# Attention epilogue on ScalarE, a longer gate lookahead and a new order of first loads in a decoder block

**Profile.** The page is one execution under the profiler, slowest core; times in us unless marked ns, Lnnn a source line. Parts: engine busy times, 40 slices in busy tenths (PEclk is TensorE's granted clock), DMA queues, the critical chain, the costliest instruction groups (busy, mean ns, idle before and its releaser), DMA issues.

```text
span 1209.1 us, 19601 instructions; the slowest of 8 cores (1191.6 to 1209.1 us)
## 1 busy us (share of the span) xinstructions
PE 1036.7 (86%) x6644; PEld 562.2 (46%) x6644; DVE 641.0 (53%) x1298; ACT 394.7 (33%) x675; POOL 360.6 (30%) x417
## 2 busy tenths in 40 slices
PE   0199897978968777786998999999988999999996
PEld 0054453544534433332443444444387844444886
DVE  4484768677686344553555874334334554433335
ACT  1362554544535413242443401111144121111121
POOL 1132647565386330000000911111057221111013
PEclk9999998999989887898999999999999999999998
DMA  8974441612224332226844034767539656659155
GB/s 284 294 157 52 74 106 56 118 53 60 82 56 57 47 44 22 31 43 101 188 44 126 14 36 48 86 76 88 65 49 114 124 105 84 88 70 133 22 77 140
DMA packets 126401, 106.24 MB, mean 88 GB/s; under 512 B 38496, under 2 KB 111456, under 8 KB 126304
## 3 DMA queue, kind: packets, MB, share of 16 engines
q0 software_dynamic: 104832, 48.24, 34.8%
q1 hardware_dynamic: 21472, 56.75, 15.6%
HBM read 140.62 MB, written 8.39 MB: 123 GB/s over the span
## 4 chain that ended last, share of the span: by engine, by line
PE 64%; DVE 10%; DMA 9%; issue 7%; POOL 3%; SPq 3%; ACT 3%; DVEq 0%; POOLq 0%; ACTq 0%
PE ps L674 12%; PE ps L678 12%; PE ps L691 7%; PE ps L467 5%; PE ps L611 4%; PE ps L529 4%; PE ps L474 3%; PE ps L482 3%; DMA mem<-w_ffn_out 3%; PE ps L507 3%; PE ps L422 3%; PE ps L562 2%; PE ps L652 2%; DMA mem<-w_ffn_in 2%; PE ps L627 2%
## 5 line engine op out<-in xcount | busy, mean ns | idle before, releaser
L761 ACT ACTIVATE mem<-ps 128x1024 bf16<-128x1024 f32 (+1 forms) x144 | 140.4, 977 | 154.1 <-PE ps L507 153.6
L674 PE MATMUL ps<-mem 128*128 128x512 bf16 x704 | 167.1, 380 | 4.2 <-DMA mem<-w_ffn_in 4.2
L678 PE MATMUL ps<-mem 128*128 128x512 bf16 x704 | 167.2, 381 | 0.0
L691 PE MATMUL ps<-mem 128*128 128x256 bf16 x1408 | 155.8, 273 | 10.3 <-DMA mem<-w_ffn_out 8.2
L691 PEld LDWEIGHTS ps<-mem 128*128 128x128 bf16 x1408 | 137.1, 98 | 27.6 <-issue 11.9
L1183 DVE SCALAR_TENSOR_TENSOR mem<-mem,ps 128x512 f32<-128x512 f32 x88 | 60.5, 688 | 156.1 <-ACT mem L842 156.1
L842 ACT ACTIVATE mem<-ps 128x512 f32<-128x512 f32 x88 | 52.5, 597 | 271.7 <-PE ps L674 271.7
L529 PE MATMUL ps<-mem 128*128 128x129 bf16 x1088 | 89.4, 227 | 27.8 <-DVE mem L990 23.8
L674 PEld LDWEIGHTS ps<-mem 128*128 128x128 bf16 x704 | 68.8, 98 | 87.8 <-issue 5.9
L678 PEld LDWEIGHTS ps<-mem 128*128 128x128 bf16 x704 | 69.2, 98 | 84.0 <-issue 1.7
L529 PEld LDWEIGHTS ps<-mem 128*128 128x128 bf16 x1088 | 75.5, 101 | 65.0 <-issue 37.2
(11 more groups left out here) (131 smaller groups left out, 1461.2 us busy)
## 6 DMA issues: line engine op xcount, KB each, us to landing
mem<-w_ffn_in POOLq DMA_DIRECT2D x44, 512.0 KB, 9.0
mem<-x SPq DMA_DIRECT2D x32, 512.0 KB, 12.6
mem<-w_adaT SPq DMA_DIRECT2D x32, 512.0 KB, 4.0
mem<-w_ffn_out POOLq DMA_DIRECT2D x8, 1408.0 KB, 17.3
mem<-w_adaT SPq DMA_DIRECT2D x8, 1024.0 KB, 19.9
mem<-w_in POOLq DMA_DIRECT2D x32, 256.0 KB, 7.2
out<-mem SPq DMA_DIRECT2D x64, 128.0 KB, 2.2
mem<-mem SPq DMA_DIRECT2D x128, 32.0 KB, 1.9
```

The lines of the kernel that those rows point to most:

```text
L674: I = e.matmul(bank(ba), lhsT=w[:, kc, fi * 128:(fi + 1) * 128], rhs=H2T[:, kc, sl], start=(kc == 0), stop=(kc == 7))
L678: I = e.matmul(bank(bu), lhsT=w[:, kc, 256 + fi * 128:256 + (fi + 1) * 128], rhs=H2T[:, kc, sl], start=(kc == 0), stop=(kc == 7))
L691: I = e.matmul(bank(b)[:, 0:256], lhsT=ACTT[f][:, t * 128:(t + 1) * 128], rhs=WO[k % 2][:, f, :], start=(f == 0), stop=(f == NF - 1))
L761: e.activation(out=PT[g % 4][:, :, 0:n], in_=two_banks(g)[:, :, 0:n], func=AF.Exp, scale=0.125).then_inc(ac_p.sem, ac_p.up(g))
```

**Timings so far.**

| | before |
|---|---|
| time, median of 3 runs | 1207.12 us (1205.12 to 1212.46) |
| profiled execution: its own time, its span | 1210.64 us, 1209.1 us |
| spans of the eight cores | 1191.6 to 1209.1 us |
| busy TensorE, VectorE, ScalarE, GpSimd | 1036.7, 641.0, 394.7, 360.6 us |
| first matmul behind the transposes on the chain that ended last | at 57.01 us |

**Reference program.**

```python
h = rmsnorm(x, norm1_g) * (1.0 + sc1) + sh1              # sh1, sc1, gt1, ... = silu(c) @ w_ada + b_ada
q, k, v, glu, gates = split(h @ w_in)                     # 512, 512, 512, 1024, 2048 columns
# differential attention, 4 heads; causal, with a relative position bias
w = softmax(q1 @ k1.T / 8 + bias) - lam * softmax(q2 @ k2.T / 8 + bias)
a = rmsnorm(w @ v, attn_sub_g) * 0.8                      # per head and query, over 128 columns
a = a.reshape(s, 512) @ w_o_attn
# convolution branch: 31 taps, depthwise, causal
u = u_lin * sigmoid(u_gate)                               # from glu
u = silu(layernorm(conv(u) + conv_b))
cv = u @ w_o_conv + b_o_conv
y = sigmoid(g_attn) * a + sigmoid(g_conv) * cv
x = x + gt1 * (y @ w_out)
h2 = rmsnorm(x, norm2_g) * (1.0 + sc2) + sh2
fg, fu = split(h2 @ w_ffn_in)                             # 2 x 2816 columns
x = x + gt2 * ((silu(fg) * fu) @ w_ffn_out)
return rmsnorm(x, final_g)                                # s = 2048 rows, 1024 columns
```

**Modification.** At a chunk's end one ScalarE instruction copies both banks (`oS`), VectorE combines, ScalarE squares and sums, GpSimd takes the power alone, and VectorE scales (`attn_norm`, seven slots behind the chunk's end); the transposes go from seven to nine slots behind. The later columns of `ada` move within each head to slots 12, 15, ..., 33; each head keeps its filler units as they were. The gate stages run four units ahead instead of two, the ring of gate tanhs has three buffers instead of two, and the layernorm has two `ln_zp` buffers, ScalarE's part one iteration and VectorE's product two tiles behind; it starts at iteration 8 instead of 5. The output projection waits for the quarter of y that it reads. At the start four tiles of x come first, then w_ada, then the rest of x, then the bias table and lambda; the value weights are loaded without a wait; the work on the bias and on lambda stands behind the first norm.

```diff
-TAIL = {g + 7: k for g, k in CHUNK_END.items()}
-NSLOT = NS + 12
-ADA2 = {4 * i + 3: 16 + i for i in range(32)}
+TAIL = {g + 9: k for g, k in CHUNK_END.items()}
+NSLOT = NS + 14
+ADA2 = {36 * (i // 8) + 12 + 3 * (i % 8): 16 + i for i in range(32)}
...
-        ta_ring = [V(o_TMP + (8 + 2 * i) * KB, F32, 512) for i in range(2)]
+        ta_ring = [V(o_TMP + i * KB, F32, 512) for i in (8, 10, 14)]
...
-        ln_zp = V(o_TMP + 16 * KB, F32, 512)
+        ln_zp = THF
...
-        LN_AT = {5 + (i * 3) // 2: i for i in range(17)}
-        GT_AT = {6: 0, 8: 1, 10: 2, 12: 3, 14: 4}
+        LN_AT = {8 + i * 4 // 3: i for i in range(18)}
+        GT_AT = {7: 0, 9: 1, 11: 2, 13: 3, 15: 4}
...
                 if p == 0:
-                    claim(4, ac_o1, k)
-                    claim(5, dv_o2, k)
+                    claim(4, ac_o, k)
+                    claim(5, ac_o, k)
...
-                if it + 2 < 32:
-                    gate_a(it + 2)
+                if it + 4 < 32:
+                    gate_a(it + 4)
...
-            q.wait_ge(dv_y, dv_y.at('c', 7, 3))
             for t in range(NT):
+                q.wait_ge(dv_y, dv_y.at('c', 7, t // 4))
...
-                    e.copy(out=o1s[k % 3], in_=o_bank(4)).then_inc(ac_o1.sem, ac_o1.up(k))
+                        q.wait_ge(dv_ant, dv_ant.at(k - 3))
+                        q.wait_ge(ac_sq, ac_sq.at(k - 3))
+                    e.copy(out=oS[k % 3], in_=ps[:, 2048:3072].rearrange("p (s c) -> p s c", c=256)[:, :, 0:129]).then_inc(
+                        ac_o.sem, ac_o.up(k))
...
+                if g - 4 in CHUNK_END:
+                    k = CHUNK_END[g - 4]
+                    q.wait_ge(dv_d, dv_d.at(k))
+                    for s_ in range(2):
+                        I = e.activation(out=oS[k % 3][:, 2 + s_, 0:128], in_=oS[k % 3][:, s_, 0:128], func=AF.Square,
+                                         accum_out=epi[k % 3][3][:, s_:s_ + 1])
+                    I.then_inc(ac_sq.sem, ac_sq.up(k))
...
-                if g:
-                    q.wait_ge(dv_u2, dv_u2.at(g - 1))
+                if g >= 2:
+                    q.wait_ge(dv_u2, dv_u2.at(g - 2))
...
-                if it >= 2:
-                    q.wait_ge(dv_y, dv_y.at('a', *GA[it - 2]))
+                if it >= 3:
+                    q.wait_ge(dv_y, dv_y.at('a', *GA[it - 3]))
...
-                if LN_AT.get(it, 16) < 16:
-                    ln_act(LN_AT[it])
+                if LN_AT.get(it - 1, 16) < 16:
+                    ln_act(LN_AT[it - 1])
...
-                if g >= 1:
-                    k = g - 1
+                if g >= 2:
+                    k = g - 2
                     q.wait_ge(ac_ln, ac_ln.at(k))
...
-            load_x(0)
...
-            load_x(1)
+            for t in range(4):
+                load_x(t)
             for w in range(8):
                 e.dma_start(out=WADA[w], in_=wada_d[2 * w:2 * w + 2].rearrange("a p k -> p a k")).then_inc(
                     d_wa[w].sem, d_wa[w].up(by=16))
-            load_x(2)
-            load_x(3)
+            for t in range(4, NT):
+                load_x(t)
```

More of the change, by code:

```diff
@@ L219, in program @@
         po_set, po_rs, po_step = sig("po_set"), sig("po_rs"), sig("po_step")
-        po_xs, po_wb, po_ant, po_cs = sig("po_xs"), sig("po_wb"), sig("po_ant"), sig("po_cs")
+        po_xs, po_wb, po_pw, po_cs = sig("po_xs"), sig("po_wb"), sig("po_pw"), sig("po_cs")
         pe_gt, pe_tr, pe_v = sig("pe_gt"), sig("pe_tr"), sig("pe_v")
@@ L227, in program @@
         ac_c, ac_ss, ac_ht = sig("ac_c"), sig("ac_ss"), sig("ac_ht")
-        ac_lam, ac_eb, ac_glu, ac_p, ac_o1 = sig("ac_lam"), sig("ac_eb"), sig("ac_glu"), sig("ac_p"), sig("ac_o1")
+        ac_lam, ac_eb, ac_glu, ac_p, ac_o = sig("ac_lam"), sig("ac_eb"), sig("ac_glu"), sig("ac_p"), sig("ac_o")
+        ac_sq = sig("ac_sq")
         ac_ln, ac_var, ac_gate, ac_ff = sig("ac_ln"), sig("ac_var"), sig("ac_gate"), sig("ac_ff")
@@ L233, in program @@
                                                           sig("dv_v"), sig("dv_ht"), sig("dv_xs"))
-        dv_q, dv_u, dv_p, dv_o2, dv_m, dv_an = (sig("dv_q"), sig("dv_u"), sig("dv_p"), sig("dv_o2"), sig("dv_m"),
-                                               sig("dv_an"))
+        dv_q, dv_u, dv_p, dv_d, dv_ant, dv_an = (sig("dv_q"), sig("dv_u"), sig("dv_p"), sig("dv_d"), sig("dv_ant"),
+                                                sig("dv_an"))
         dv_conv, dv_ln, dv_u2, dv_y = sig("dv_conv"), sig("dv_ln"), sig("dv_u2"), sig("dv_y")
@@ L323, in program @@
         th_c = V(o_V, F32, 1024)
-        lamr = V(o_V + 4096, F32, 256)
-        lamt = V(o_V + 5120, F32, 128)
+        lamr = V(o_TMP + 16 * KB, F32, 256)
+        lamt = V(o_TMP + 17 * KB, F32, 128)
         junk_a = V(o_WB, BF16, 1024)
@@ L340, in program @@
         WIN = [V(o_WIN + i * 8192, BF16, 8, 512) for i in range(2)]
[L341 to L348, removed]
+        oS = [V(o_TMP + i * 2080, F32, 4, 129) for i in range(3)]
+        ant = [V(o_TMP + 6240 + i * 512, BF16, 2, 128) for i in range(3)]
         gluT = [V(o_TMP + 8 * KB + i * 2048, F32, 512) for i in range(2)]
@@ L364, in program @@
         ln_xn = [V(o_TMP + (4 + 2 * i) * KB, F32, 512) for i in range(2)]
-        ta_ring = [V(o_TMP + (8 + 2 * i) * KB, F32, 512) for i in range(2)]
-        ln_th = [V(o_TMP + (12 + 2 * i) * KB, F32, 512) for i in range(2)]
-        ln_zp = V(o_TMP + 16 * KB, F32, 512)
+        ta_ring = [V(o_TMP + i * KB, F32, 512) for i in (8, 10, 14)]
+        ln_th = [V(o_TMP + i * KB, F32, 512) for i in (12, 16)]
+        ln_zp = THF
         gdiag = [V(o_TMP + 18 * KB + i * 512, F32, 128) for i in range(4)]
@@ L393, in two_banks @@
             return ps[:, b * 512:(b + 2) * 512].rearrange("p (j c) -> p j c", c=512)
-        def o_bank(b):
-            return bank(b).rearrange("p (s c) -> p s c", c=256)[:, :, 0:129]
-        LN_AT = {5 + (i * 3) // 2: i for i in range(17)}
-        GT_AT = {6: 0, 8: 1, 10: 2, 12: 3, 14: 4}
+        LN_AT = {8 + i * 4 // 3: i for i in range(18)}
+        GT_AT = {7: 0, 9: 1, 11: 2, 13: 3, 15: 4}
         GA = [(f, m) for f in range(8) for m in range(4)]
@@ L489, in attn_tail @@
                 claim(b, dv_an, k)
-                q.wait_ge(po_ant, po_ant.at(k))
+                q.wait_ge(dv_ant, dv_ant.at(k))
                 pb = bank_bf(b).rearrange("p (a b) -> p a b", b=128)
@@ L576, in gt_item @@
                 I.then_inc(pe_gt.sem, pe_gt.up(i))
-            gate_a(0)
-            gate_a(1)
+            for it in range(4):
+                gate_a(it)
             for k in late_tails:
@@ L593, in _ @@
                 I.then_inc(pe_gate.sem, pe_gate.up('a', f, m))
-                if it == 2:
+                if it == 5:
                     bs, bq = banks.ring('sum'), banks.ring('sq')
@@ L613, in gate_c @@
                 I.then_inc(pe_gate.sem, pe_gate.up('gc', f, m))
-            gate_c(0)
-            gate_c(1)
+            for it in range(4):
+                gate_c(it)
             q.wait_ge(d_woc, d_woc.at())
@@ L621, in _ @@
                 f, m = GA[it]
-                if it + 2 < 32:
-                    gate_c(it + 2)
+                if it + 4 < 32:
+                    gate_c(it + 4)
                 bv = banks.ring('c', f, m)
@@ L721, in norm1_ev @@
                 I.then_inc(ac_ht.sem, ac_ht.up(1, pr))
[L723 to L726, removed]
+            for t in range(4):
+                square1(t)
+            for pr in range(8):
+                norm1_ev(pr)
+                if pr < 6:
+                    square1(2 * pr + 4)
+                    square1(2 * pr + 5)
             q.wait_ge(d_bias, d_bias.at())
@@ L731, in _ @@
                              bias=negb31[:, h:h + 1], scale=1.0).then_inc(ac_eb.sem, ac_eb.up(h))
[L732 to L738, removed]
+            q.wait_ge(dv_set, dv_set.at('lams'))
+            e.activation(out=lams[:, 2:4], in_=lams[:, 0:2], func=AF.Exp).then_inc(ac_lam.sem, ac_lam.up())
             for g in range(NSLOT):
@@ L744, in _ @@
                     if k >= 3:
-                        q.wait_ge(po_ant, po_ant.at(k - 3))
-                    e.copy(out=o1s[k % 3], in_=o_bank(4)).then_inc(ac_o1.sem, ac_o1.up(k))
+                        q.wait_ge(dv_ant, dv_ant.at(k - 3))
+                        q.wait_ge(ac_sq, ac_sq.at(k - 3))
+                    e.copy(out=oS[k % 3], in_=ps[:, 2048:3072].rearrange("p (s c) -> p s c", c=256)[:, :, 0:129]).then_inc(
+                        ac_o.sem, ac_o.up(k))
                 for unit in DONE.get(g - 1, ()):
@@ L762, in _ @@
                                  scale=0.125).then_inc(ac_p.sem, ac_p.up(g))
+                if g - 4 in CHUNK_END:
[5 more added lines that the diff above has]
+                    I.then_inc(ac_sq.sem, ac_sq.up(k))
             def ln_act(g):
                 q.wait_ge(dv_ln, dv_ln.at('xn', g))
-                if g:
-                    q.wait_ge(dv_u2, dv_u2.at(g - 1))
+                if g >= 2:
```

(121 more changed lines are left out.)

**Estimate beforehand.** TensorE was taken to bound the kernel, the change acting where it stands still or runs at a lower granted clock. Gains of 10 + 18 + 30 + 9 = 67 us gave 1140 us, range 1115 to 1172 us.

**After the run.** Change in run time: +2.8%.

The changed kernel takes 1242.97 us (median of 4 runs, 1240.97 to 1243.31) against 1207.61 us before: a ratio of 1.0284, 95% interval 1.025 to 1.0318. It is slower by 2.8%, where 1140 us was forecast. The profiled execution took 1242.99 us, its span is 1241.4 us.

A forecast was written before the change was run, and what follows sets the result against it.

The forecast's parts named there:

- 30 us were counted as gained in the attention gates: Gate stage: 314 matmuls need 67 us and took 100; layernorm tiles one and two steps behind gain 30 of 33 us.
- 9 us behind them: After the attention gates: covering the 7.0 us wait for the layernorm's output, with the waits at the projection, gains 9 us.
- the wait for the layernorm's output: Gate stages: the 7.0 us wait is covered by four gate units; 9 us counted with the waits at the projection.
- the theory of the layernorm: Gate stage: handing layernorm tiles back and forth holds ScalarE's tanh, which TensorE awaits; the new order gains 30 us.
- nearly the limit: Gate stage: with layernorm tiles one and two steps behind, VectorE is nearly the limit, so 30 of 33 us are counted.
- 18 us counted: Attention: ScalarE's copy avoids VectorE's backlog and TensorE's 23.8 us wait, but its squares wait for VectorE's combine; gains 18 us.
- The strongest way to the other side: Attention: ScalarE's list waits for VectorE at 32 chunk ends, 109 us, giving about 1245 us; chance of slower 0.05.
- 10 us counted: Start: four tiles first and bias work later remove the bias table wait; the start hangs on w_ada; gains 10 us.

**Why the prediction was wrong.**

The forecast was 1140 us and the kernel took 1243 us.

**The step that failed** is that four gate units of lookahead cost nothing and cover waits: 30 us were counted as gained in the attention gates and 9 us behind them, and nothing was set against them for the lookahead. (A gate unit is eight matmuls into one PSUM bank, which is free again when ScalarE has taken its tanh.) The main cause of the measured outcome is that the lookahead was doubled inside the same ring of eight PSUM banks. Each unit takes two banks, one for the gate and one for the output. In the convolution gates a unit four ahead then takes the bank of the gate unit whose output TensorE is about to make, and must wait for its tanh, which stands in ScalarE's list behind newer work. With two units ahead again in both gate stages, and all the rest of the change kept, the kernel took 1146.0 us; so the four units cost 97 us (1243.0 less 1146.0; by the ratios to the kernel before, 1.0284 less 0.9432, it is 103 of its 1207.6 us). With four units kept, and separate banks for gate units, outputs and small sums in both stages, it took 1146.1 us, so it is the bank and not the depth. I looked at the ring for neither stage; I took the lookahead as slack.

- **Convolution gates.** They were counted as gaining, with the wait for the layernorm's output covered. They went from 95.8 to 134.4 us. In most units TensorE idled 1.42 us of 4.17 us (24 waits, 35.0 us together), because ScalarE's tanh comes behind its copy of the output just made. Four units ahead put into the kernel before, alone, took 133.2 us in this stage and 1247.2 us in all. The wait for the layernorm's output, which the four units were to cover, did not go either: 7.0 us before, 5.9 us after.
- **Attention gates.** The 30 us were counted for the layernorm's tiles going one and two steps behind. With that order and two units ahead the stage fell from 136.0 to 97.2 us, 38.8 us. This fits the theory of the layernorm, but no run has its order alone: that run also has the third tanh buffer and two edits that "The change" does not name, the layernorm's sums three units later and the first gate weights loaded twenty slots earlier. VectorE, which was held to be nearly the limit, was not: from 420 to 470 us of that run it was busy for 34.34 us and TensorE for 47.34 us. The row has the length, the busy us of TensorE, its weight loads, VectorE, ScalarE and GpSimd, the granted clock, the DMA share and GB/s:

```profile
420.00:470.00 50.00, 47.34 (x226) 23.21 (x229) 34.34 (x67) 23.59 (x35) 3.50 (x4) 1.00 0.30 37
```

  With four units ahead the stage took 155.5 us. There the tanh stands behind ScalarE's part of a layernorm tile, which waits for VectorE. The timeline of the changed kernel:

```profile
520.84 0.82 ACT L767 ACTIVATE mem<-mem 128x512 f32<-128x512 f32 x1 [5.40 <-DVE mem L1079]
...
521.56 0.80 ACT L769 ACTIVATE mem<-mem 128x512 f32<-128x512 f32 x1
...
522.27 0.57 ACT L777 ACTIVATE mem<-ps 128x512 f32<-128x512 f32 x1
...
522.99 1.89 PE L554 MATMUL ps<-mem 128*128 128x512 bf16 x8 [2.45 <-ACT mem L777]
```

  VectorE's last product for an older tile (L1079) lets ScalarE begin the tile (L767, L769), then comes the tanh (L777), and TensorE has stood still for 2.45 us. This is gate unit 26, which takes the bank of unit 22. Only some of the 43.3 us of waiting for the tanh in this stage is of that plain kind. Read from the program, the layernorm's two sums and four broadcasts of other gates (gt1 and gt2 of the reference) take banks of the same ring, and each such taking shifts the turns: output 11 got the bank of gate unit 12, one later than its own, and waited 4.69 us, and 21.7 of the 43.3 us stand ahead of outputs. The longest wait, 8.30 us, is that of gate unit 11, which got the bank of unit 8; ahead of unit 8's tanh stands the layernorm's variance, where ScalarE waits 9.01 us and loads two tables of 1.28 us each. The longest was 5.7 us before. With two units ahead the turns shift in the same way, but each bank is that of a unit two older, counted from the output that TensorE has reached, and none of these waits is left.
- **Attention.** The size was about right: 18 us counted, 21.1 us measured (316.7 to 295.6 us). The 23.8 us that the value matmuls waited for VectorE's copy are gone; for ScalarE's copy (L737) they wait 1.5 us. No run takes the parts of the change in this stage one by one. From the changed kernel, 100 to 400 us:

```profile
PE ps L521 <- ACT mem L737: 1.5, 2, 0.7
```

  The strongest way to the other side had ScalarE wait 109 us for VectorE's combine (L997). It waits 11.2 us in all, in 9 waits. The forecast for that way was about 1245 us (its own terms, 1140 and 109, make 1249); that the kernel took 1243 us is chance, for the cause was another.

```profile
ACT mem L759 <- DVE mem L997: 11.2, 9, 2.6
```

- **The start.** The direction was right, the size was not: 10 us counted, 3.3 us measured at the first scores. The value matmuls begin at 51.4 instead of 57.0 us. What ends the start now is w_ada, and it lands later than before, where the forecast had it land anyway: with four tiles of x ahead of it its last piece was issued at 22.6 us instead of 15.5 us, a 1 MB piece landed 24.4 us behind its issue instead of 19.9 us (medians), and the factor that VectorE makes of it was begun at 48.81 us instead of 43.63 us. Whether the value weights, loaded at the same time, have a share in that, no run shows. From the changed kernel, first 64 us:

```profile
ACT mem L711 <- DVE mem L922: 30.8, 1, 30.8
PE ps L414 <- ACT mem L711: 30.1, 1, 30.1
```

  ScalarE's first scaling of the norm (L711) waits 30.8 us for the factor from w_ada (L922), and TensorE waits for ScalarE.

With two units ahead the kernel took 1146.0 us, near the 1140 us of the sum, but its terms did not all hold, and that they add up is partly luck. By the stages of the profiled runs, the start gained 2.7 us where 10 were counted, attention 23.3 us where 18, the attention gates 38.8 us where 30, and all that stands behind them lost 3.3 us where 9 were counted as gained.

The Trainium skill, "Perfetto Trace Analysis", section "Optimization Strategy", says that the same gap repeating on the engine that should be saturated can mean that there is not enough SBUF or PSUM for the next tile. The trace agrees: 24 waits of gate units for the tanh in the convolution gates, at most 1.7 us each and 35.0 us together, and none for that tanh once each kind of tile has its own banks. All eight banks were in use in either case; what was short, read from the program, was the time from one use of a bank to the next.

**What to carry to other kernels.**

A deeper lookahead is only slack if the buffers grow with it. For a ring of fixed size, work out which earlier unit a new one displaces, and what stands ahead of that unit's reader in its engine's list; here going from two to four units ahead in eight banks took two units of 2.6 us of slack away. Count every tile that takes from the ring, small sums too, since each shifts the turns of the others. If one ring serves several kinds of tile, giving each kind its own banks is worth a try before changing the depth.

**What the runs showed of the hardware.**

- **The granted clock fell where TensorE waited long, and not beside the short waits of the convolution gates.** After TensorE's 8.30 us of idling in the attention gates a gate unit of eight matmuls took 3.22 us instead of 1.89 us, and from 420 to 470 us, within that stage, the mean granted clock was 0.86, with 130 matmuls; with two units ahead in both stages it was 1.00 over the same time, with 226. The Trainium skill, "TensorE: Matmul & The Clock Gate", section "What's actually happening", says that the throttled state is the default and activity releases it; the trace agrees. In the convolution gates, where TensorE idled 1.42 us in each 4.17 us, the granted clock stayed at 1.00 (2.4 GHz) from 600 to 650 us. The same page's section "A second HAM failure mode: psum-queue depth-cycling" reports a kernel whose clock goes up and down as it idles briefly between groups in different PSUM banks; here the measurement differs, and the loss is the waiting alone.
- **VectorE's multiply-adds took about four times as long in a few places where GpSimd was at work.** In the kernel before, two multiply-adds of a combine (L1007) took 0.61 to 0.73 us in 28 of the 32 chunks. Three took 2.41 to 2.47 us, and in each of them GpSimd was multiplying or adding tiles at the time; at 266.39 us it was 2.47 us, beside tiles of 128x512, and at 115.11 us, with GpSimd idle, 0.62 us. No run takes GpSimd's work away, so the cause is not shown. This is part of the backlog behind which VectorE's copy of the bank stood: TensorE waited 7.96 us for it until 273.32 us.
